# Moving the fourth output block of a seven-product gate layer from a PSUM bank to a doubled SBUF buffer

### What is the reference?

```python
D_MODEL = 1024; BATCH = 8; SEQ = 4096; D_FF = 2816

def swiglu(h, w1, w3, w2):
    return (jax.nn.silu(h @ w1) * (h @ w3)) @ w2
...
x = x + 0.5 * swiglu(rmsnorm(x, ffn1_norm_g[l]), ...)
x = x + hybrid_mixer(...)
x = x + 0.5 * swiglu(rmsnorm(x, ffn2_norm_g[l]), ...)
return rmsnorm(x, final_norm_g)
```

### What does the change do?

`c22` (L534) no longer goes to bank X. The SBUF tile `r7` gets a second buffer, `c22` is written over it in place, and `m2` (L512) reads it there. `c22` then no longer waits for `sil1`, which reads bank X. The first product of a unit waits for `sil1` of two units before, where it waited for `m2`. `r7` waits for `m2` of two units before, where it waited for `c22` of the unit before.

```diff
-        self.u2, self.r7 = at("u2", [128, 512], F32, tmp + 4096), at("r7", [128, 512], F32, tmp + 6144)
+        self.u2 = at("u2", [128, 512], F32, tmp + 4096)
+        self.r7 = [at("r7%d" % i, [128, 512], F32, o) for i, o in enumerate((tmp + 6144, (203776, 69760)[p]))]
...
         if n >= 2:
-            e.wait_ge(F.m2, n - 1)
+            e.wait_ge(F.sil1, n - 1)
         self.pe_product(e, self.X, n, 0, self.H[:, 0:4, :], True).then_inc(F.p1, 1)
...
                 if q == 0:
+                    e.wait_ge(F.sil1, NFF * i + 21)
                     e.wait_ge(F.m2, NFF * i + 21)
...
                 elif q == 1:
+                    e.wait_ge(F.sil1, NFF * i + 22)
                     e.wait_ge(F.m2, NFF * i + 22)
...
     def dve_m2(self, e, n, f):
-        ... in0=self.sil[1][n % 2][:, :], in1=self.X[n % 2][:, :], op=ALU.mult).then_inc(self.F.m2, 1)
+        ... in0=self.sil[1][n % 2][:, :], in1=self.r7[n % 2][:, :], op=ALU.mult).then_inc(self.F.m2, 1)
...
         e.wait_ge(F.p7, n + 1)
-        if n >= 1:
-            e.wait_ge(F.c22, n)
-        e.tensor_tensor(out=self.r7[:, :], in0=v1[:, :], in1=Z[:, :], op=ALU.add).then_inc(F.r7, 1)
+        if n >= 2:
+            e.wait_ge(F.m2, n - 1)
+        e.tensor_tensor(out=self.r7[n % 2][:, :], in0=v1[:, :], in1=Z[:, :], op=ALU.add).then_inc(F.r7, 1)
...
         e.wait_ge(F.p5, n + 1)
         e.wait_ge(F.r7, n + 1)
-        e.wait_ge(F.sil1, n + 1)
-        e.tensor_tensor(out=X[:, :], in0=self.r7[:, :], in1=Y[:, :], op=ALU.add).then_inc(F.c22, 1)
+        e.tensor_tensor(out=self.r7[n % 2][:, :], in0=self.r7[n % 2][:, :], in1=Y[:, :], op=ALU.add).then_inc(F.c22, 1)
```

More of the change, by code:

```diff
@@ L511, in dve_m2 @@
         e.wait_ge(self.F.c22, n + 1)
-        e.tensor_tensor(out=self.aTt[:, f, 512:1024], in0=self.sil[1][n % 2][:, :], in1=self.X[n % 2][:, :], op=ALU.mult).then_inc(self.F.m2, 1)
+        e.tensor_tensor(out=self.aTt[:, f, 512:1024], in0=self.sil[1][n % 2][:, :], in1=self.r7[n % 2][:, :], op=ALU.mult).then_inc(self.F.m2, 1)
     def dve_unit(self, e, n, f):
```

### What does the profiler show before the change?

The page is one execution under the profiler, slowest core; times in us unless marked ns, Lnnn a source line. Parts: engine busy times, 40 slices in busy tenths (PEclk is TensorE's granted clock), DMA queues, the critical chain, the costliest instruction groups (busy, mean ns, idle before and its releaser), DMA issues.

```text
span 2764.0 us, 51699 instructions; the slowest of 8 cores (2739.9 to 2764.0 us)
## 1 busy us (share of the span) xinstructions
PE 2610.6 (94%) x16520; PEld 1285.6 (47%) x16520; DVE 1556.0 (56%) x2427; ACT 1368.8 (50%) x1934; POOL 1142.4 (41%) x1017
## 2 busy tenths in 40 slices
PE   5899999999999999998889988889899999999998
PEld 2344444444444444445555555554344444444444
DVE  6574774674673587874322211256665765775762
ACT  3350550451450355545788999984433532542541
POOL 5671671681570353442111000125744743761750
PEclk9999999999999999997999999989999999999999
DMA  5963553563448334336432110325844544544522
GB/s 164 227 201 133 176 206 130 170 212 129 165 148 194 120 115 145 116 98 161 124 98 68 63 63 32 112 88 179 238 148 168 184 153 153 183 153 147 189 100 99
DMA packets 114231, 397.52 MB, mean 144 GB/s; under 512 B 12848, under 2 KB 48304, under 8 KB 90928
## 3 DMA queue, kind: packets, MB, share of 16 engines
q1 hardware_dynamic: 106064, 377.35, 40.4%
q0 software_dynamic: 7904, 16.86, 3.7%
HBM read 343.00 MB, written 68.03 MB: 149 GB/s over the span
## 4 chain that ended last, share of the span: by engine, by line
PE 71%; ACT 7%; issue 6%; DVE 5%; POOL 5%; DMA 5%; DVEq 0%; ACTq 0%; POOLq 0%; SPq 0%
PE A_X L33 11%; PE C_X L33 11%; PE A_Y L317 7%; PE C_Y L317 7%; PE D_pS L33 6%; ACT D_PT L1392 6%; PE A_X L317 5%; PE A_Z L317 5%; PE C_Z L317 5%; PE C_X L317 5%; PE B_pP L33 3%; PE D_pY L33 2%; DMA C_stg<-f2w 2%; PE D_pO L33 2%; DMA A_stg<-f1w 2%
## 5 line engine op out<-in xcount | busy, mean ns | idle before, releaser
L1392 ACT ACTIVATE D_PT<-D_pS 128x1024 bf16<-128x1024 f32 x576 | 517.6, 950 | 96.6 <-PE D_pS L33 84.9
L33 PE MATMUL A_X<-A_W2h,A_aT 128*128 128x512 bf16 x1408 | 309.9, 379 | 0.1
L251 POOL TENSOR_TENSOR A_ring<-A_stg 128x1024 bf16<-128x1024 f32 x88 | 208.3, 2367 | 217.5 <-PE A_Y L317 116.0
L317 PE MATMUL C_Y<-C_S,C_ring 128*128 128x512 bf16 x1056 | 260.6, 381 | 18.2 <-DVE C_X L534 18.2
L1268 POOL TENSOR_TENSOR D_rr<-D_ss,G_mhalf 128x4 f32<-128x4 f32 x64 | 65.1, 1018 | 512.0 <-DVE D_ss L1415 512.0
L317 PE MATMUL A_Y<-A_S,A_ring 128*128 128x512 bf16 x1056 | 260.3, 382 | 15.4 <-DVE A_X L534 15.3
L33 PEld LDWEIGHTS D_pO<-D_V,D_PT 128*128 128x128 bf16 x4224 | 207.7, 99 | 115.5 <-issue 12.0
L251 POOL TENSOR_TENSOR C_ring<-C_stg 128x1024 bf16<-128x1024 f32 x88 | 208.3, 2367 | 109.5 <-PE C_Y L317 56.0
L33 PE MATMUL D_pO<-D_V,D_PT 128*128 128x65 bf16 x4224 | 229.2, 196 | 0.5 <-ACT D_PT L1392 0.5
L33 PEld LDWEIGHTS A_X<-A_W2h,A_aT 128*128 128x128 bf16 x1408 | 136.4, 98 | 159.7 <-issue 1.2
L33 PE MATMUL D_pS<-D_qc,D_Kb 70*128 70x512 bf16 (+3 forms) x672 | 193.3, 360 | 16.4 <-ACT D_PT L1392 12.9
(11 more groups left out here) (174 smaller groups left out, 4553.0 us busy)
## 6 DMA issues: line engine op xcount, KB each, us to landing
A_stg<-f1w SPq DMA_DIRECT2D x88, 1024.0 KB, 4.9
C_stg<-f2w SPq DMA_DIRECT2D x88, 1024.0 KB, 5.6
A_xres<-x SPq DMA_DIRECT2D x32, 512.0 KB, 3.3
x1s<-A_xres SPq DMA_DIRECT2D x32, 512.0 KB, 2.8
B_xin<-x1s SPq DMA_DIRECT2D x32, 512.0 KB, 6.0
D_xres<-x1s SPq DMA_DIRECT2D x32, 512.0 KB, 4.2
x2s<-D_xres SPq DMA_DIRECT2D x32, 512.0 KB, 2.9
C_xin<-x2s SPq DMA_DIRECT2D x32, 512.0 KB, 5.0
```

The costliest lines, as they stand in the source:

```text
L33: return e.matmul(out, lhsT=lhsT, rhs=rhs, start=first, stop=last)
L251: e.tensor_tensor(out=rg[:, 3:5, :, :], in0=st[:, 1, :, :].rearrange("p (m k) f -> p m k f", m=2), in1=st[:, :, 0:4, :], op=ALU.subtract). ...
L317: ins = e.matmul(out[n % 2][:, :], lhsT=rg[:, block, k, :], rhs=moving[:, k, :], start=first and k == 0, stop=k == 3, skip_group_check=True)
L1392: e.activation(out=self.PT[n % 3][:, 0:width], in_=self.pS[n % 2][:, 0:width], func=AF.Exp).then_inc(self.s_P, 1)
```

### How fast was the old version?

| what | value |
|---|---|
| time, median of three | 2764.39 us |
| profiled execution | 2765.5 us |
| its span, core 4, the slowest | 2764.0 us |
| spans of the eight cores | 2739.9 to 2764.0 us |
| TensorE busy | 2610.6 us, 94% of the span |
| VectorE, ScalarE, GpSimd busy | 56%, 50%, 41% |
| one matmul of a unit, 512 columns | 381 ns mean between start and modelled end |
| `v1` copy on ScalarE (L441) | 597 ns |
| a VectorE product of two SBUF tiles of 128x512 f32 (L1002, stage B) | 693 ns |
| weights of one unit | 1024 KB, 4.9 us to landing in stage A, 5.6 us in stage C (medians) |

### Did it help?

Run time stayed within half a per cent, down by 0.30%.

The changed kernel is faster. Its time is 0.9970 of the time before, with a 95% interval of 0.9961 to 0.9978. The medians of 17 executions each were 2757.22 us after and 2765.12 us before. A second measurement gave 0.9974 (0.9959 to 0.9989).

A forecast was written before the change was run, and what follows sets the result against it. The prediction took TensorE to run without a gap mid-block, so only p3's waits for c22 at late loads counted. Keeping 1.3 us at each of three made 4 us of gain; the forecast was 2760.2 us, between 2752 and 2767.

The forecast's parts named there:

- the 4 us of the sum: Predicted gain, 3 x 1.3 = 4 us: first block of A, first block of C, one load in C's second block.
- the change acts only at late loads: Where p3 waits for c22 behind sil1 on ScalarE: 13 waits, 33.5 us in all; mid-block, TensorE runs without a gap.
- the wait moves to `v1`: p3 and the product behind it run while ScalarE waits; TensorE then stops at the next product needing v1.
- the gain is lost while one load follows another: During consecutive loads, the loads and GpSimd's sums set the pace; the gain stays only at the stretch's end.
- 1.3 us is kept where such a stretch ends: At the end of consecutive loads, 1.3 us of each wait is kept; VectorE's two more sums take some back.
- three waits count, 1.3 us each: Three stretch ends in the chain: first block of A, first block of C, one load in C's second block; 4 us.
- a shorter wait may spare slow matmuls: After a long wait four matmuls take 1.86 us, where eight took 1.73; sparing some was left in the range.
- the sums cost the same, 0.69 us either way: On VectorE, the sums were claimed to take 0.69 us each before and after the change.
- The way to a slower kernel: m2 and c22 meet GpSimd's sums in SBUF: 0.7 us longer at about 12 loads, 2772 us; slower had chance 0.12.

### Why the prediction held the time, and which steps failed

The main cause of the gain is that `c22`, and with it the product p3, no longer waits for `sil1`, which stands behind a weight copy on ScalarE. With that one wait put back the changed kernel took 0.9998 of the time before (0.9981 to 1.0015), and 0.9995 (0.9986 to 1.0005) with `m2` also made as short as before. With only ScalarE's order turned in the kernel before, so that a late load no longer holds `sil1`, the time was 0.9955 (0.9937 to 0.9972). The change itself gave 0.9970 (0.9961 to 0.9978).

The prediction was 2760.2 us, 0.15% below the 2764.39 us it started from, in a range of 2752 to 2767. The measured gain is 0.30%, about 8 us of the slowest core, twice the 4 us of the sum. A gain of over 0.2% had been given a chance of 0.36, less than the 0.52 for a time within 0.2%. By steps:

- *That the change acts only at late loads, and that the wait moves to `v1`.* Right. The undisturbed blocks of stage A stayed within 0.2 us. TensorE's long waits went from `c22` (18.2 and 15.3 us on the slowest core) to `v1` (12.4 and 10.3 us).
- *That the gain is lost while one load follows another, and 1.3 us is kept where such a stretch ends.* Half right. The first blocks of A and C took 151.7 and 143.7 us before, 151.2 and 144.8 after. So the change kept about nothing there, though the sum counted 1.3 us for each. The dearer `m2` took it back: with `m2` at 0.683 us these blocks took 150.0 and 142.4 us, 1.7 and 1.3 us less than before.
- *That three waits count, 1.3 us each.* Mis-sized. The sum went by the longest pieces of one core's chain, and so had only one load in the later blocks of C. It placed that one in the second block; on that core the third block starts at 2324.5 us, so the load at 2330 us is in the third. In two profiles of before, a wait of over 0.3 us for `c22` stands in each of the three later blocks on nearly every core (47 of 48 cases), and the longest is 4.5 us. The three blocks together took 406.9 us before, 403.7 us after, and 399.6 us with `m2` short as well. TensorE's idle time in them fell by 1.6 us a core with the change as it stands, about 0.5 us a block, and by 5.0 us, about 1.7 us a block, with `m2` short. The dearer `m2` stands between the two: waits for `c22` are 2.9 us a core of what is left with the change, and none with `m2` short.
- *That a shorter wait may spare slow matmuls.* The direction was right, and it was left to the range. Half clock in these three blocks fell from 19 stretches in two profiles to one. Behind a wait of 4.49 us for `c22` four matmuls took 1.86 us. In the changed kernel, at a load 2 us less late, they took 1.02 us behind a wait of 0.47 us for `v1`.
- *That the sums cost the same, 0.69 us either way.* Wrong, and this is the step that failed outright. It holds for `c22` (0.677 us). But `m2` went from 0.68 us to 1.01 us in the mean and 3.35 us at the most on the slowest core, because it now reads two SBUF tiles while GpSimd forms its sums: where it met no GpSimd instruction it took 0.684 us. With `sil2` left in PSUM, `m2` took 0.683 us again and the kernel 0.9939 (0.9917 to 0.9960): the mean core fell from 2747.9 to 2740.6 us, another 7.3 us. The intervals of the two ratios lie end to end, so that size is rough.

The way to a slower kernel that the prediction named was that `m2` and GpSimd meet in SBUF, at 0.7 us for each of 12 loads, 8 us in all. The meeting is real and its price was near that total, though not counted load by load. It was taken from a gain that was larger than forecast. Without the dearer `m2` the gain would have been about 13 us in the core mean (2754.0 to 2740.6), and the time 0.9939 of 2764.39, or 2747.5 us, below the range. The two errors had opposite signs, so it is partly luck that the time came out in the range.

The Trainium skill, on the page "SBUF — State Buffer", section "Summary: rules for kernel authors", says that when a VectorE instruction has two SBUF inputs and a GpSimd instruction reads SBUF, the second one to issue is blocked until the first has finished. The trace agrees: an `m2` that started 0.13 us after a GpSimd sum of 2.35 us ended 0.54 us after it, having taken 2.76 us, and the GpSimd sum that then met it took 1.43 us in place of 1.17.

What stays open: the profiles account for 3.5 of the 6.1 us that the timed executions show for the mean core. The rest was not located; the two profiled executions of the kernel before were 2.3 us quicker than its mean. Nor is it shown why the slowest core gained about 2 us more than the mean.

### What carries over to other kernels?

When an engine's queue holds a short operation that others wait for behind one that needs a transfer, look for every place where the transfer is late, on every core and in every block, and not only for those on one core's list of longest pieces. Turning the order of the two in that queue gave 0.9955 of the time here, and a new buffer 0.9970, so it gained at least about as much, for no memory. Before an operand of VectorE moves from PSUM to SBUF, see whether the operation then reads two SBUF tiles, and what GpSimd does at that time.

### What did the runs show of the hardware that was not expected?

A VectorE product of two SBUF tiles of 128x512 took 0.69 us in stage B, but in the units `m2` took a median of 0.82 us and up to 3.35 us, where GpSimd was forming sums of SBUF tiles, and 0.684 us where it met no GpSimd instruction. With one of its two inputs in PSUM it took 0.683 us at the same place, and GpSimd's second sum fell from 1.40 to 1.17 us.

The price of a wait of TensorE went beyond its length: behind waits of 4.49 and 4.18 us the matmuls ran at half clock, 1.86 to 1.91 us for four in place of 1.03.
